# A two-layer trunk on eight cores: sums of weights moved, a norm's chain reordered, weights stored later

### What does this kernel compute?

```python
for layer in range(2):
    hn = rmsnorm(h, norm_mix_g[layer])
    if layer == 0:
        z = hn @ even_w_in                                 # 1024 -> 1536
        ya = mixer_a(gelu(u), gelu(v), ...)                # gated by a 128x128 matrix per head
        yb = mixer_b(zb, w_pool, scale)                    # trailing means, minus identity
        h = h + concat([ya, yb]) @ even_w_out
    else:
        z = hn @ odd_w_in                                  # 1024 -> 2560
        c = causal_depthwise_conv(ca * sigmoid(cgt), w_dw) + b_dw   # 31 taps
        yc = silu(layernorm(c, ln_g, ln_b))                # "conv norm", 512 channels
        yd = dbg * causal_depthwise_conv(dcg * dxin, d_w_dw)        # 3 taps
        h = h + concat([yc, yd]) @ odd_w_out
    hn = rmsnorm(h, norm_ffn_g[layer])
    h = h + (silu(hn @ wg) * (hn @ wu)) @ wd               # 1024 -> 2816 -> 1024
return rmsnorm(h, final_norm_g)
```

### What does the change do?

Quads 3 to 5 of layer 0 are made in step 1 while TensorE is in layer 0's down product of tile 2, in `hA`, `mixE` and `hB`; on VectorE they stand ahead of conv norm of tile 1, and on ScalarE their stores stand ahead of its square root. Two small activations on a tile of their own are put ahead of conv norm's square root and its SiLU. The first two subtractions of conv norm stand ahead of the reciprocal. TensorE's `ln_sums` comes earlier in step 1 (in the first half of the down product in place of the second) and for the last tile. Layer 1's up weights are stored at their second use in place of the first, and its gate weights and the last (mixed) unit at the fourth in place of the second; until then each use is a converting load.

```diff
-    return {(0, 2): (0, 0), (1, 1): (0, 3), (0, 3): (1, 0), (1, 2): (1, 3)}.get((lead, t))
+    return {(0, 2): (0, 0), (0, 3): (1, 0), (1, 2): (1, 3)}.get((lead, t))
@@ keep_use
+    if u[0] == "gu" or u[0] == "kn" and u[2] == 1:
+        return 1 + 2 * (at % 2)
@@ quad_view
+        if lead == 0 and j > 2:
+            flat = (hA[:].rearrange("p k w -> p (k w)"), mixE[:].rearrange("p k w -> p (k w)"),
+                    hB[:, 2:8, :].rearrange("p k t -> p (k t)"))[j - 3]
@@ TensorE, step i, layer 0's down product of tile i+1 (not of seven products)
                     for part in ffn_down(0, i + 1, 0):
-                        pass
+                        if i and part == 1:
+                            ln_sums(i)
                     for part in ffn_down(0, i + 1, 1):
-                        if part == 0:
+                        if i == 0 and part == 0:
                             ln_sums(i)
@@ TensorE, the last tile's conv norm
                 for part in ffn_down(1, i, 0):
+                    if part == 2:
+                        ln_sums(i + 1)
+                for part in ffn_down(1, i, 1):
                     pass
-                for part in ffn_down(1, i, 1):
-                    if part == 0:
-                        ln_sums(i + 1)
@@ ScalarE, ln_rest
+            e.activation(out=tiny[:, 0:1], in_=small[:, 0:1], func=AF.Sqrt)
             w.wait_ge(S.lvar, t)
             e.activation(out=Fp[5][:, 0:T], in_=Fp[6][:, 0:T], func=AF.Sqrt, bias=small[:, 0:1]).then_inc(*S.lsqrt.up(t))
+            e.activation(out=tiny[:, 1:2], in_=small[:, 0:1], func=AF.Silu)
@@ ScalarE, quad_load
+            elif lead == 0:
+                w.wait_ge(S.qkeep[j % 3], (lead, j - 3))
+                if j == 4:
+                    w.wait_ge(S.qkeep[2], (lead, 2))
+                w.wait_ge(S.ps, ("up", 0, 2, FC - 1, (32, W)))
@@ ScalarE, step i
+                if i == 1:
+                    for j in (3, 4, 5):
+                        quad_load(0, j)
+                    for j in (3, 4, 5):
+                        quad_store(0, j)
                 ln_rest(i)
                 squares(i + 1, 2)
+                if i == 1:
+                    w.wait_ge(S.qkeep[0], (0, 3))
...
                 squares(i, 3)
+                if i == 1:
+                    w.wait_ge(S.qkeep[1], (0, 4))
+                    w.wait_ge(S.qkeep[2], (0, 5))
                 in_odd(i + 1, not by_dma(nt, i, 3))
@@ VectorE, ln_steps
+            for c in range(2):
+                e.tensor_tensor(out=Fp[c][:, 0:T], in0=acc[:, c, :], in1=mean, op=ALU.subtract).then_inc(
+                    *S.lrec.up((t, c + 1)))
+                yield
             w.wait_ge(S.lsqrt, t)
             e.reciprocal(out=rstd, in_=msq).then_inc(*S.lrec.up((t, 0)))
@@ VectorE, step i, where the down product is not of seven products
+                    ln = ln_steps(i)
+                    if i:
+                        for j in (3, 4, 5):
+                            quad_sums(0, j)
+                        for _ in range(3):
+                            next(ln)
                     down_resid(0, i + 1, 0)
-                    ln_rest(i)
+                    for op in ln:
+                        pass
                     down_resid(0, i + 1, 1)
```

More of the change, by code:

```diff
@@ L262, in build @@
     small = sb("small", [128, 4], F32)
+    tiny = sb("tiny", [128, 4], F32)
     wsT = sb("wsTb", [128, 4, 128], BF16)
@@ L343, in quad_copies, with quad_view @@
                 if d[1] == lead and any(d[3] < a + n and a < d[4] for a in (k, KH + k))]
-    def quad_view(j):
-        flat = (Fall[:, 0:4, :].rearrange("p f w -> p (f w)").bitcast(BF16),
-                Fall[:, 4:8, :].rearrange("p f w -> p (f w)").bitcast(BF16), mixE[:].rearrange("p k w -> p (k w)"))[j % 3]
+    def quad_view(lead, j):
+        if lead == 0 and j > 2:
+            flat = (hA[:].rearrange("p k w -> p (k w)"), mixE[:].rearrange("p k w -> p (k w)"),
+                    hB[:, 2:8, :].rearrange("p k t -> p (k t)"))[j - 3]
+        else:
+            flat = (Fall[:, 0:4, :].rearrange("p f w -> p (f w)").bitcast(BF16),
+                    Fall[:, 4:8, :].rearrange("p f w -> p (f w)").bitcast(BF16), mixE[:].rearrange("p k w -> p (k w)"))[j % 3]
         return flat[:, 0:2048 * QUADS[j][1]].rearrange("p (q n) -> p q n", q=4)
@@ L1137, in quad_load @@
                 two = st_d[lead].ap()[:, STREAM["b12"] * 512 * c:(STREAM["b12"] * c + 2 * KH) * 512]
-                e.dma_start(out=quad_view(j)[:, 2 * c:2 * c + 2, :],
+                e.dma_start(out=quad_view(lead, j)[:, 2 * c:2 * c + 2, :],
                             in_=two.rearrange("p (r n) -> p r n", r=2)[:, :, k * 512:(k + n) * 512]).then_inc(
@@ L1145, in quad_store @@
             for q, name in enumerate(("t1", "t4", "t3", "t2")):
-                e.dma_start(out=entries(lead, name, k, n), in_=quad_view(j)[:, q, :]).then_inc(
+                e.dma_start(out=entries(lead, name, k, n), in_=quad_view(lead, j)[:, q, :]).then_inc(
                     *S.qkeep[j % 3].up((lead, j, name) if q < 3 else (lead, j)))
@@ L1260, in quad_sums @@
         def quad_sums(lead, j):
-            b11, b21, b12, b22 = (quad_view(j)[:, q, :] for q in range(4))
+            b11, b21, b12, b22 = (quad_view(lead, j)[:, q, :] for q in range(4))
             w.wait_ge(S.qload[j % 3], (lead, j))
@@ L1520, in ln_steps @@
                     w.wait_ge(S.lsilu, (t, c - 2))
-                e.tensor_tensor(out=ft, in0=acc[:, c, :], in1=mean, op=ALU.subtract).then_inc(*S.lrec.up((t, c + 1)))
-                yield
-                w.wait_ge(S.lrec, (t, c + 1))
+                    e.tensor_tensor(out=ft, in0=acc[:, c, :], in1=mean, op=ALU.subtract).then_inc(*S.lrec.up((t, c + 1)))
+                    yield
+                w.wait_ge(S.lrec, (t, c + 1 if c > 1 else 0))
                 e.tensor_tensor(out=ft, in0=ft, in1=rstd, op=ALU.mult).then_inc(*S.lft.up((t, c)))
```

### What did one profiled run look like?

One profiled execution on the slowest core, in us unless ns is written; L12 is line 12 of the kernel. 1 busy time (PEld: TensorE's weight loads), 2 busy tenths in 40 slices (PEclk: granted clock), 3 DMA queues, 4 the chain that ended last, 5 costly groups with the idle time before them and its releaser, 6 DMA issues.

```text
span 2606.1 us, 38220 instructions; the slowest of 8 cores (2591.3 to 2606.1 us)
## 1 busy us (share of the span) xinstructions
PE 2531.6 (97%) x12832; PEld 1210.7 (46%) x12832; DVE 1708.0 (66%) x2520; ACT 683.9 (26%) x1179; POOL 345.0 (13%) x548
## 2 busy tenths in 40 slices
PE   6999999899999999999999999999999999999998
PEld 3585544344444444444444444444444444444443
DVE  5523987746477656787757857688657867579622
ACT  4522114223142221322223222222213222231221
POOL 3101022111111011100101011101101001010110
PEclk9999999999999999999999999999999999999999
DMA  9899998997679777985758566765849557573342
GB/s 210 176 207 186 241 214 193 205 221 231 231 202 240 242 228 265 260 278 209 248 203 259 186 194 239 235 227 181 266 180 282 194 197 250 194 236 147 134 179 98
DMA packets 171645, 558.16 MB, mean 214 GB/s; under 512 B 87072, under 2 KB 89504, under 8 KB 127168
## 3 DMA queue, kind: packets, MB, share of 16 engines
q1 hardware_dynamic: 143328, 445.83, 50.9%
q0 software_dynamic: 14688, 86.83, 18.9%
q10 hardware_dynamic: 13440, 23.07, 2.9%
HBM read 533.45 MB, written 75.50 MB: 234 GB/s over the span
## 4 chain that ended last, share of the span: by engine, by line
PE 83%; DMA 11%; DVE 2%; SPq 1%; issue 1%; ACT 1%; POOL 1%; DVEq 0%; POOLq 0%; ACTq 0%
PE ps L542 51%; PE ps L550 12%; PE ps L753 10%; PE ps L706 7%; DMA kept<-sb_wr 6%; DMA sb_wr<-w_units 4%; PE ps L781 1%; DMA sb_wr<-kept 1%; DMA kept<-sb_h 1%; PE ps L534 1%; SPq L1943 0%; DVE sb_Fall L1515 0%; DVE sb_h L1389 0%; POOL sb_rsd L1711 0%; PE ps L594 0%
## 5 line engine op out<-in xcount | busy, mean ns | idle before, releaser
L542 PE MATMUL ps<-sb_hA,sb_wr 128*128 128x512 bf16 (+1 forms) x4160 | 835.3, 362 | 2.6 <-DMA sb_wr<-kept 1.6
L542 PE MATMUL ps<-sb_hB,sb_wr 128*128 128x512 bf16 (+1 forms) x3200 | 694.9, 379 | 17.8 <-DMA sb_wr<-w_units 8.6
L1439 DVE SCALAR_TENSOR_TENSOR sb_acc<-sb_hc,sb_cw,sb_acc 128x512 f32<-128x512 bf16 x960 | 668.2, 749 | 0.0
L542 PEld LDWEIGHTS ps<-sb_hA,sb_wr 128*128 128x128 bf16 x4160 | 405.8, 98 | 423.3 <-issue 7.0
L542 PEld LDWEIGHTS ps<-sb_hB,sb_wr 128*128 128x128 bf16 x3200 | 311.7, 98 | 392.9 <-issue 29.3
L1402 DVE TENSOR_TENSOR sb_actT<-ps,sb_Fall 128x512 bf16<-128x512 f32 (+2 forms) x376 | 246.7, 657 | 364.5 <-PE ps L542 343.7
L1043 ACT ACTIVATE sb_Fall<-ps 128x512 f32<-128x512 f32 (+2 forms) x376 | 214.3, 571 | 895.9 <-PE ps L542 777.4
L753 PE MATMUL ps<-sb_wr,sb_actT 128*128 128x512 bf16 x1188 | 260.8, 379 | 0.0
L957 ACT ACTIVATE sb_hnt<-sb_h 128x1024 bf16<-128x1024 f32 x161 | 168.9, 1051 | 318.0 <-DVE sb_h L1389 237.9
L1389 DVE TENSOR_TENSOR sb_h<-ps,sb_h 128x512 f32<-128x512 f32 x184 | 120.5, 686 | 187.2 <-PE ps L706 106.7
L706 PE MATMUL ps<-sb_wr,sb_actT 128*128 128x512 bf16 x1028 | 225.3, 379 | 0.2 <-DVE sb_actT L1402 0.2
(11 more groups left out here) (140 smaller groups left out, 1388.8 us busy)
## 6 DMA issues: line engine op xcount, KB each, us to landing
sb_wr<-kept SPq DMA_DIRECT2D x213, 1024.0 KB, 7.0
sb_wr<-stream SPq DMA_DIRECT2D x70, 896.0 KB, 5.2
sb_wr<-w_units POOLq DMA_DIRECT2D x53, 1024.0 KB, 17.1
sb_wr<-stream SPq DMA_DIRECT2D x36, 1024.0 KB, 6.2
kept<-sb_wr SPq DMA_DIRECT2D x32, 1024.0 KB, 16.0
sb_g<-grow SPq DMA_DIRECT2D x38, 512.0 KB, 9.5
sb_h<-x SPq DMA_DIRECT2D x33, 512.0 KB, 11.9
out<-sb_h POOLq DMA_DIRECT2D x28, 512.0 KB, 9.2
```

The costliest lines, as they stand in the source:

```text
L542: i = e.matmul(p[:, 0:n], view[:, k, oc * 128:(oc + 1) * 128], src[:, k, seg[0]:seg[1]], start=k == 0, stop=k == KC - 1)
L1439: e.scalar_tensor_tensor(out=acc[:, c, :], in0=src, scalar=col, in1=acc[:, c, :], op0=ALU.mult, op1=ALU.add).then_inc(*S.tap.up((t, c, j)))
```

### How long did it take before?

| what | value |
|---|---|
| time, median (lowest) | 2611.68 us (2609.68 us) |
| the profiled execution | 2607.92 us, span 2606.1 us |
| TensorE busy | 2531.6 us (97%) |
| TensorE busy in the first 65 us | 41.26 us |
| VectorE, ScalarE, GpSimd busy | 66%, 26%, 13% |
| an up stage of one tile and layer, on the chain | 76.13 us |
| DMA share, 455 to 520 us (tile 0, layer 1's up stage) | 1.02 |
| DMA share, 780 to 845 us (tile 1, layer 1's up stage) | 1.01 |
| TensorE waiting for converted weights, 420 to 525 us | 8.2 us |
| TensorE waiting for kept weights, 760 to 900 us | 5.2 us |

### Did it help?

New time over old: 1.0123, so slower.

The change makes the kernel slower: 1.0123 of the time before, 95% interval 1.0087 to 1.016. The kernel before took 2613.1 us (median) in this comparison, so that is about 2645 us; the profiled execution took 2648.14 us (before 2607.92 us). The loss is not the same on all cores: in the profiled execution their spans run from 2575.5 to 2646.6 us (before 2591.3 to 2606.1 us), and the slowest sets the time.

A forecast was written before the change was run, and what follows sets the result against it. TensorE, busy 97% of the span, was taken as the bound, so only its idle time of some 75 us could change. Conv norm's gain, tile 0's gain and the new waiting summed to about -7 us: 2604 us, range 2592 to 2617.

The forecast's parts named there:

- Conv norm's shorter chain: Three places where TensorE waits for VectorE, 10.6 us in all: some 3.1 us off the chain, 8 to 10 us back.
- Fewer stores in tile 0's up stage: Tile 0's up stage loses five stores, 15 us of DMA, where TensorE waited for converted weights: 4 to 5 us back.
- Tile 1's up stage: Comes out even: five loads cost 3 us more each, but 5 MB of sums' traffic leave.
- The moved sums: Layer 0's sums ahead of the norm on VectorE: 2.6 MB must land and be added within half the down product; unpriced.
- Converting loads in tiles 2 and 3: Tile 2's stage gains 18 us of DMA, tile 3's about 36 us with its stores: 5 to 8 us of new waiting.
- the prediction's storing terms: Up stages: tile 0 gives 4 to 5 us back, tile 1 even, tiles 2 and 3 cost 5 to 8 us.
- The prediction's strongest way to the other side: Converting loads starve TensorE in tiles 1 to 3 by 25 us in place of 6, about 2622 us; no own chance.
- the prediction's one price of 3 us per MB: All DMA engines: about 3 us for a kept load or store of 1 MB, against 6 us for a converting load.

### Why was the prediction wrong?

It forecast 2604 us, between 2592 and 2617, and the chip took about 2645 us. Point by point:

- **Conv norm's shorter chain, 8 to 10 us back: right.** With that part alone the kernel took 0.9971 of the time before, 7.6 us less (3.9 to 11.5 by the interval), and the three waits of 3.4 to 3.7 us of TensorE for VectorE were gone.
- **Fewer stores in tile 0's up stage, 4 to 5 us back: right as far as the trace shows.** TensorE's wait there for converted weights was 3.5 to 9.3 us on the eight cores before and 2.7 us or less after. With the storing put back alone it was 3.7 to 9.4 us again.
- **Tile 1's up stage, which was to come out even: nearly so.** TensorE waited 2.6 to 5.2 us there for kept weights before (the bf16 copies), and 1.5 to 8.2 us for converted ones after.
- **The moved sums (layer 0's last three pieces, now made ahead of the norm), a doubt with no price: they cost nothing on balance, but not for the reason hoped.** Ahead of the norm, on VectorE, they also stand ahead of the additions that free the banks of the down product's first half. With `ln_sums` moved into that half, the order in which the program hands out banks gives the second half two of those; this is read from the code. With the storing put back as before, TensorE waits 1.8 to 18.8 us there, from core to core, and 1.0 us where the sums are put back too. The layer 1 up stage that lost the sums' traffic waits less in return, and the kernel comes to 0.9967 of the time before, against 0.9971 without the moved sums. With only the last, late-landing piece put behind the norm, the wait is at most 4.5 us.
- **Converting loads in tiles 2 and 3, 5 to 8 us of new waiting: wrong, and this is the step that failed.** With the storing put back alone the kernel went from 1.0123 to 0.9967 of the time before, about 41 us, where the prediction's storing terms came to 0 to 4 us of loss together. The term was worked out from DMA time per MB. By that measure the stage had room, and it did: with every converting load in place but the transposes beside them made by TensorE, the kernel took 1.0012 of the time before and TensorE waited at most 3.0 us at a time in these two steps on any core. What the sum left out is what else uses the DMA engines there: SyncE's transposes, four of which take 18.02 to 48.59 us beside converting loads in place of 13.11 to 14.22, and the kept weights that stand behind them.

**The main cause** of the slowdown is that the converting loads (f32 weights that GpSimd loads as bf16) now run beside the DMA transposes of normed rows that SyncE issues in steps 2 and 3 of the main loop. Four transposes that held SyncE for 13.11 to 14.22 us before, from core to core, took 18.02 to 48.59 us, most on the slowest core, with the DMA share at 1.27 and only 120 GB/s moved. The rows they make, and the kept weights that SyncE can issue only behind them, come late, and TensorE stands still at once for 14 to 37 us on some cores (13.9 to 34.5 us in the changed kernel, up to 36.7 us with the sums left in place). With the new storing rule and the sums left where they were, the kernel took 1.0119 of the time before, all of the loss; with the old rule and the sums moved, 0.9967; with these transposes on TensorE, 1.0012 in place of 1.0123. The last step is worth 0.0111 of 2613.1 us, 29 us (19 to 39 by the two intervals), net of the work that TensorE takes over.

The prediction's strongest way to the other side, converting loads that starve TensorE in tiles 1 to 3 by 25 us, named the right loads and stages, but not the mechanism, and so priced the risk by bytes. Its 2622 us is below what was measured.

Storing at the second use for all units, which keeps steps 2 and 3 free of converting loads, is no cure either: 1.003 of the time before, and TensorE then waits 14.4 to 16.3 us for converted weights in step 1 on the three slowest cores.

The Trainium skill, page "DMA: Bandwidth & Descriptors", section "Issuing engines are not separate DMA queues", states that DMAs from ScalarE, SyncE and GpSimd end up on the same 16 DMA engines and interleave there. The trace agrees: beside GpSimd's loads SyncE's four transposes took 18.02 to 48.59 us, without them 13.11 to 14.22. Page "Advanced Engine Details and Errata" of the Trainium skill, section "X-Bar Transpose (TRN2)", has "TRN2 transpose DMAs are as fast as regular DMAs"; here the measurement decides against it. In the kernel before, 1459 to 1464 us on core 6, nothing but packets of under 512 B was moved, those of four transposes of 128x1024 bf16 (1 MB together), and the engines moved 191 GB/s at a share of 1.04; at 1110 to 1114 us, with plain loads, they moved 390 GB/s at 0.99. So a transpose cost about twice the DMA time of a plain load even without converting loads, which the prediction's one price of 3 us per MB for all but converting loads and outputs hides.

What stays open: why the stretching differs so much between cores that run the same program (18 us on some, 49 us on another), and what in the DMA engines a converting load and a transpose compete for. A queue of its own for the transposes was not tried.

### What carries over to other kernels?

A DMA's price is not only its bytes: before moving a transfer into another stage, list what else is issued there and in whose queue the next weights stand, since one slow kind holds up all that the same engine issues behind it. When a stage's DMA share rises while its GB/s fall, look for the mix of kinds rather than for bytes. On several cores the time is the slowest core's: here three of eight waited 18.3, 24.9 and 34.5 us at once for transposed rows or kept weights, one 13.9 and the other four at most 7.2, and the core with 34.5 set the time.

### What was not expected of the hardware?

- A DMA share above 1 with 120 GB/s (converting loads and transposes together), against a share of 1.07 with 298 GB/s for the same transposes beside plain loads alone before (1090 to 1105 us).
- The spread: with one program on all cores, one group of four transposes took 18.02 us on core 5 and 48.59 us on core 7 of the same execution. In the kernel without the moved sums it was another group, 49.78 us on core 2.
- A table load of 1.28 us can be hidden by a one-column activation of the wanted function put ahead of the wait; that activation took 0.20 us. With conv norm's part alone (core 7) the load for the square root ended at 697.72 us and the square root began at 713.41; the load for the SiLU ended at 715.43 us and the reciprocal, the next on the chain, began at 719.88.
